# Modulation products of a two-layer diffusion trunk: how four column groups share the sum, and which engine turns the result

## The chip, the cores and the metric

The kernel runs on one core of a Trainium2 chip. The metric is the time of one execution on the device, in microseconds (us), the median over several runs. The core's engines work side by side, each in its own order, and wait for each other by semaphores: TensorE (PE in the profile; PEld is its loading of weights), VectorE (DVE), ScalarE (ACT), GpSimd (POOL), and SyncE (SP), which issues most DMA transfers. TensorE writes its results into eight banks of 128 partitions by 512 float32 elements.

## What is computed

One inference step of a trunk of two layers over 384 tokens (128 of context, 256 latent), with model width 1024, all in float32. Layer 0 mixes tokens by a gated linear recurrence in 8 heads (HGRN2), layer 1 by differential attention in 8 heads; each is followed by a mixture of 16 experts. What the change touches is the modulation: for each layer a vector of 6144 values, for the context and for the latent tokens, that shifts, scales and gates the features.

```python
def modulation(cvec, w_ada, b_ada):
    m = jax.nn.silu(cvec) @ w_ada + b_ada
    return jnp.split(m, 6, axis=-1)
```

So there are two conditioning vectors of 1024 features (one for the context, one for the latent tokens), and for each layer a matrix of 1024 x 6144. The values are wanted with the feature on the partition, as they scale and shift tiles that have features on the partitions.

## The kernel before

The matrix of a layer is cut into 12 blocks of 512 columns, 24 blocks in all, of 2 MB each. SyncE loads each block into one of the slots of a ring: 128 partitions, 8 chunks of 512 columns, each chunk one eighth of the 1024 features. `cT` holds silu(c) for each chunk as 32 columns, of which two are used, for the two vectors.

`modulation_products` multiplies a block. TensorE's array is used in four groups of 32 columns, and group g writes partitions 32g to 32g+31 of a bank. Group g takes the chunks 2g and 2g+1, with all 512 columns of the block as the moving operand; so the bank holds four part sums, each with two rows of use, and the feature lies along the bank. ScalarE then copies the bank to SBUF (`raw_out`, L1207; `early_raw`, L1361; `late_raw`, L1368). TensorE transposes the copy in four pieces of 128x128 into another bank (`turn_rows`, L537), and VectorE sums over the groups (`turned_columns`, L1538) and adds the bias (L1539) into `adaln`. Semaphores count it: `mod_raw` the copies, `mod_T` the turns, `mod_cols` the finished blocks.

The blocks are spread over the program, each engine's order written out by hand:

- The opening does blocks 0, 2, 1 and 3 of layer 0 (`first_block`, `first_turn`), between the turns of the features and the first projections of head 0 (`proj`, L893).
- The scans of heads 0 to 7 (`scan`) follow. A scan begins with the product of q and kd (L918), which raises `lev_f`. Then come seven levels, between which TensorE puts in the next head's projections piece by piece (`following`, L893 and L902). At its end stands a modulation product of blocks 4 to 11 (`ada_block`). The turn of that block stands near the start of the next scan, behind the product of q and kd. VectorE's part of it stands behind its copies of the head before (L1975), of v (L1921) and the product of q and f (L1923), and behind the wait for `lev_f`.
- Head 7 has no next head. In the place of the projections stand four early blocks of layer 1 (`early_part`), whose turned values VectorE takes after the scan.
- The g products (`g_tile`, L1019) follow, then the output and the experts of layer 0.
- In layer 1's attention there are 24 units (8 heads of three tiles). The remaining eight blocks of layer 1 go one to a head: the product at the second tile (`late_product`), the turn at the third (`late_turn`), VectorE's part at the first tile of the next head. TensorE's scores (L1118), its transposes of the probabilities (L1127) and its products with v (L1138) stand around them, ScalarE's exponentials (L1488) between.

Of the kernel before, what the change touches and what calls it, by code (L numbers as in the profile page):

```python
# [25 lines left out]
ALU = mybir.AluOpType  # L26
# [6 lines left out]
P = 128  # L33
# [105 lines left out]
def trunk(nc, a, out):  # L139
    with ExitStack() as ctx:  # L140
# [45 lines left out]
        def down_rows(slot):  # L186
# [18 lines left out]
            mod_raw=("mod_raw", 0, 12), mod_T=("mod_T", 0, 12),  # L205
# [16 lines left out]
        def need(eng, n, name, count):  # L222
# [7 lines left out]
            "states", "o_done", "o_out", "silu_g", "g_mm", "gated", "state_out",  # L230
            "next_raw", "next_T")}
# [17 lines left out]
        EARLY_SLOTS = ((4, 4, 240), (0, 5, 96), (5, 4, 272), (4, 5, 256))  # L249
        FIRST_BLOCKS = (0, 2, 1, 3)  # L250
# [268 lines left out]
        def _(pe):  # L519
# [15 lines left out]
            def turn_rows(raw, b, to):  # L535
                for j in range(4):
                    last = nc.tensor.transpose(bank[to][:, j * P:(j + 1) * P], raw[:, b, j * P:(j + 1) * P], ident)  # L537
                return last

            def turn_mod(n, blk, raw, b, to, count):  # L540

                need(pe, n, "mod_raw", count)
                turn_rows(raw, b, to).then_inc(S[n]["mod_T"], 1)
# [7 lines left out]
            def first_turn(at, raw):  # L551

                if at >= 1:
                    need(pe, 0, "mod_cols", at)
                turn_mod(0, None, raw, at % 2, 7, at + 1)
# [10 lines left out]
            def early_product(blk):  # L566
# [7 lines left out]
            def early_turn(blk):  # L574

                pe.wait_ge(hg["next_raw"], blk + 1)
                turn_rows(HG["sg"], blk % 2, (1, 2, 3, 0)[blk]).then_inc(hg["next_T"], 1)

            def early_part(part):

                if part == 0:
# [12 lines left out]
                elif part == 6:  # L594
                    early_turn(3)
# [1683 lines left out]
```

## Time and profile before

| | us |
|---|---|
| median of 3 runs | 1181.83 |
| lowest and highest run | 1177.47, 1183.61 |
| span of the profiled execution (its page gives no other time for it) | 1179.7 |
| TensorE matmuls busy | 1110.8 (94%) |
| TensorE weight loads busy | 659.2 (56%) |
| VectorE busy | 414.1 (35%) |
| ScalarE busy | 229.0 (19%) |
| GpSimd busy | 128.1 (11%) |

The span runs from the first to the last instruction of one profiled execution. A row of the profile names the line of the kernel, the engine, the operation, what it writes and reads (by the program's names), the shapes, and the count. Idle time ahead of an operation is given with what ended it ("releaser"). A float32 matmul shows as two records.

### The profile page before, as it was taken

What the parts mean: (1) busy time and instruction counts of PE and PEld (TensorE: products, weight loads), DVE (VectorE), ACT (ScalarE), POOL (GpSimd) and SP (SyncE); (2) the same over time, 40 slices, a digit from 0 to 9 for tenths busy, and PEclk for the clock granted to TensorE, in tenths of its full rate; (3) what the DMA queues carried; (4) which work ended last, traced back from release to release, by engine and by line L of the source; (5) the groups of instructions that cost most, each with busy time, mean ns of one, the idle gap of its engine ahead of it and who ended that gap; (6) DMA issues with size and microseconds to landing.
All of it is one profiled execution on the core that took longest, in us unless ns stands there. A gap on an engine that the chain in (4) does not pass through costs nothing.

```text
span 1179.7 us, 19786 instructions
## 1 busy us (share of the span) xinstructions
PE 1110.8 (94%) x8488; PEld 659.2 (56%) x8488; DVE 414.1 (35%) x1058; ACT 229.0 (19%) x530; POOL 128.1 (11%) x226
## 2 busy tenths in 40 slices
PE   4999999998999999999998899989989899999996
PEld 2666666665444666666563444434545756666552
DVE  2155555655712340000113654307843320000104
ACT  3111101101211411111111311126632311111110
POOL 0343433433100000000002000000000000000003
PEclk9999999999999999999999999999999899999999
DMA  9985444446941579999999942246751499999996
GB/s 345 307 277 157 115 144 144 144 144 216 379 160 67 179 277 422 426 426 426 427 424 339 389 167 76 89 161 215 282 218 44 155 378 429 426 425 424 426 418 228
DMA packets 101888, 321.26 MB, mean 272 GB/s; under 512 B 3985, under 2 KB 39105, under 8 KB 86433
## 3 DMA queue, kind: packets, MB, share of 16 engines
q1 hardware_dynamic: 93296, 298.05, 66.0%
q0 software_dynamic: 3248, 10.87, 2.7%
q10 hardware_dynamic: 5248, 10.98, 2.4%
q8 instruction: 71, 1.16, 0.4%
q14 instruction: 25, 0.20, 0.0%
HBM read 305.73 MB, written 14.16 MB: 271 GB/s over the span
## 4 chain that ended last, share of the span: by engine, by line
PE 74%; DMA 15%; DVE 4%; issue 2%; ACT 2%; SPq 2%; POOL 1%; POOLq 0%; ACTq 0%; DVEq 0%
PE bank L741 14%; PE bank L893 11%; PE bank L1088 11%; DMA ring<-in_moe_w_down 8%; PE bank L636 7%; PE bank L763 6%; PE bank L730 4%; PE bank L902 4%; PE bank L1019 4%; PE bank L531 3%; DMA ring<-in_moe_w_up 3%; DMA ring<-in_w_ada 2%; PE bank L918 2%; PE bank L622 1%; DMA ring<-expert_rows,moe_row 1%
## 5 line engine op out<-in xcount | busy, mean ns | idle before, releaser
L741 PE MATMUL bank<-ring,xn 128*64 128x256 f32 x1536 | 170.3, 380 | 4.6 <-DMA ring<-in_moe_w_up 4.2
L741 PEld LDWEIGHTS bank<-ring,xn 128*64 128x64 f32 x1536 | 110.0, 137 | 67.8 <-DMA ring<-in_moe_w_up 7.3
L893 PE MATMUL bank<-uT,ring 128*128 128x384 f32 x384 | 135.0, 496 | 0.0
L1088 PE MATMUL bank<-ring,uT 128*128 128x512 f32 x288 | 128.7, 601 | 4.6 <-DMA ring<-in_attn_w_qkv 3.0
L1802 DVE TENSOR_TENSOR moe_hh<-xn,bank 128x256 f32<-128x256 f32 x32 | 13.5, 421 | 299.0 <-ACT xn L1281 298.9
L1088 PEld LDWEIGHTS bank<-ring,uT 128*128 128x128 f32 x288 | 54.0, 192 | 69.0 <-issue 64.7
L893 PEld LDWEIGHTS bank<-uT,ring 128*128 128x128 f32 x384 | 69.3, 190 | 41.2 <-issue 1.1
L763 PE MATMUL bank<-ring,xn 128*64 128x512 f32 x384 | 85.5, 596 | 1.8 <-ACT xn L1287 1.6
L636 PE MATMUL bank<-ring,uT 128*128 128x512 f32 x192 | 84.0, 593 | 0.0
L730 PE MATMUL bank<-moe_g,moe_h 128*128 128x128 f32 x672 | 82.5, 281 | 0.8 <-DVE moe_g L1692 0.8
L730 PEld LDWEIGHTS bank<-moe_g,moe_h 128*128 128x128 f32 x672 | 78.7, 195 | 5.8 <-issue 5.8
L1913 DVE COPY_PREDICATED hg_att<-masks,bank 128x384 f32<-128x384 uint8 x104 | 60.0, 576 | 0.0
L636 PEld LDWEIGHTS bank<-ring,uT 128*128 128x128 f32 x192 | 35.9, 190 | 42.3 <-issue 42.3
L741 PE MATMUL bank<-moe_ring,xn 128*64 128x256 f32 x512 | 57.1, 380 | 2.1 <-DMA moe_ring<-in_moe_w_up 1.8
L531 PE MATMUL bank<-ring,cT 128*32 128x512 f32 x384 | 52.1, 665 | 5.4 <-DMA ring<-in_w_ada 5.3
L763 PEld LDWEIGHTS bank<-ring,xn 128*64 128x64 f32 x384 | 26.8, 137 | 51.6 <-issue 48.3
L1281 ACT ACTIVATE xn<-bank 128x256 f32<-128x256 f32 x32 | 12.3, 383 | 203.1 <-PE bank L741 203.1
L741 PEld LDWEIGHTS bank<-moe_ring,xn 128*64 128x64 f32 x512 | 37.0, 137 | 22.8 <-issue 3.0
L902 PE MATMUL bank<-ring,uT 128*128 128x128 f32 x384 | 47.2, 277 | 0.0
L2208 POOL DMA_DIRECT2D token_table<-moe_h x6 | 3.3, 557 | 403.1 <-ACT moe_h L1226 403.1
L2225 POOL TENSOR_TENSOR moe_flag<-con 128x1 f32<-128x1 f32 x2 | 0.4, 193 | 419.2 <-DMA ring<-in_moe_w_down 419.2
L902 PEld LDWEIGHTS bank<-ring,uT 128*128 128x128 f32 x384 | 44.7, 192 | 0.6
(289 smaller groups left out, 1304.2 us busy)
## 6 DMA issues: line engine op xcount, KB each, us to landing
ring<-in_w_ada SPq DMA_DIRECT2D x24, 2048.0 KB, 10.0
ring<-in_moe_w_gate SPq DMA_DIRECT2D x24, 2048.0 KB, 18.5
ring<-in_moe_w_up SPq DMA_DIRECT2D x24, 2048.0 KB, 22.2
ring<-in_moe_w_down SPq DMA_DIRECT2D x20, 2048.0 KB, 25.2
ring<-in_hgrn_w_in SPq DMA_DIRECT2D x32, 512.0 KB, 7.8
moe_ring<-in_moe_w_gate SPq DMA_DIRECT2D x8, 2048.0 KB, 22.3
moe_ring<-in_moe_w_up SPq DMA_DIRECT2D x8, 2048.0 KB, 25.3
moe_ring<-in_moe_w_down SPq DMA_DIRECT2D x8, 2048.0 KB, 21.6
```

The lines of the kernel that those rows point to most:

```text
L531: last = mm(bank[to][32 * g:32 * g + 32, :], cT[:, 2 * g + r, :], cols(slot)[:, 2 * g + r, :], start=(r == 0), stop=(r == 1))
L636: last = mm(bank[4 + half][:, :], uT[:, k, t * P:(t + 1) * P], cols(slot)[:, k, :], start=(k == 0), stop=(k == KC - 1))
L730: last = mm(bank[half][:, k * P:(k + 1) * P], m["h"][:, t, (4 * half + k) * P:(4 * half + k + 1) * P], m["g"][:, t, :, :], start=(t == 0), ...
L741: last = mm(bank[2 + e][64 * g:64 * g + 64, 256 * part:256 * part + 256], m["xe"][:, k, 64 * e:64 * e + 64], cols(slot)[:, k, 256 * g:256 ...
L763: last = mm(bank[5 + 2 * half][64 * e:64 * e + 64, :], m["hT"][:, e, j, 64 * g:64 * g + 64], rows_of[e][:, g, j, 512 * half:512 * half + 512],
L893: last = mm(to[:, 0:TOK], w[:, k, f, :], uT[:, k, :], start=(k == 0), stop=(k == KC - 1))
L902: last = mm(bank[3][:, t * P:(t + 1) * P], uT[:, k, t * P:(t + 1) * P], w[:, k, 1, :], start=(k == 0), stop=(k == KC - 1))
L918: last = mm(to[g * size:(g + 1) * size, here], lhs[:, here], rhs[:, here], start=True, stop=True)
L1019: last = mm(bank[4 + half][:, :], uT[:, k, t * P:(t + 1) * P], cols(2 + half)[:, k, :], start=(k == 0), stop=(k == KC - 1))
L1088: last = mm(bank[b % 2][:, :], uT[:, k, t * P:(t + 1) * P], cols(slot)[:, k, :], start=(k == 0), stop=(k == KC - 1))
L1802: v.tensor_tensor(m["hh"][:, e, :], m["sg"][:, e, :], bank[2 + e][:, 256:512], ALU.mult)\
L1913: return v.copy_predicated(HG["att"][:, :].rearrange("p (t n) -> p t n", t=T), mask, src[:, 0:TOK].rearrange("p (t n) -> p t n", t=T))
```

## The change

The products are cut the other way. Each column group now goes through all eight chunks and sums them in its part of the bank. It does so for a quarter of the block's columns: group g takes, of each run of 128 columns, the 32 columns from 32g on. The moving operand thus has 128 columns in four runs of 32, and a block takes 32 instructions in place of 8. Only 128 columns of the bank are written, and the sums are whole.

VectorE then turns the bank itself, in blocks of 32x32, from the bank to SBUF (`v.transpose`). Row r of group g's part and column 32j + l become partition 32g + l and column 32j + r: the feature 128j + 32g + l lies on partition 32g + l. It then adds the bias. ScalarE's copies (`raw_out`, `early_raw`, `late_raw`), TensorE's turns and VectorE's sum over the groups are gone, with the semaphores `mod_raw`, `mod_T` and two of the early blocks.

Since VectorE reads the bank that the product wrote, TensorE waits for `mod_cols` before it writes there again. The early products have four banks, the first blocks two in turn.

```diff
             def modulation_products(slot, to):
 
-                for r in range(2):
+                for k in range(KC):
+                    weights = cols(slot)[:, k, :].rearrange("p (j g l) -> p g j l", j=4, g=4)
                     for g in range(4):
-                        last = mm(bank[to][32 * g:32 * g + 32, :], cT[:, 2 * g + r, :], cols(slot)[:, 2 * g + r, :],
-                                  start=(r == 0), stop=(r == 1))
+                        last = mm(bank[to][32 * g:32 * g + 32, 0:P], cT[:, k, :], weights[:, g, :, :],
+                                  start=(k == 0), stop=(k == KC - 1))
                 return last
...
-            def first_block(at, raw):
-
-                if at >= 1:
-                    need(pe, 0, "mod_raw", at)
-                ada_block(FIRST_BLOCKS[at], 0, 6)
+            def first_block(at):
+
+                if at >= 2:
+                    need(pe, 0, "mod_cols", at - 1)
+                ada_block(FIRST_BLOCKS[at], 0, 6 + at % 2)
...
                 pe.wait_ge(full[0][slot], landed)
-                if blk >= 1:
-                    pe.wait_ge(hg["next_raw"], blk)
-                modulation_products(slot, 0).then_inc(used[0][slot], 1)
+                modulation_products(slot, EARLY_BANKS[blk]).then_inc(used[0][slot], 1)
...
                 if h >= 1:
-                    need(pe, 1, "mod_raw", h)
+                    need(pe, 1, "mod_cols", EARLY + h)
                 modulation_products(slot, 4).then_inc(used[1][slot], 1)
...
                 if before is not None:
-                    turn_mod(0, None, raw, 1 - b, 6, before + 5)
+                    need(pe, 0, "mod_cols", before + 5)
                 if following:
                     following(0)
...
             scan(7, 1, 3, early_part, 6)
-            turn_mod(0, 11, raw, 1, 6, 12)
+            need(pe, 0, "mod_cols", 12)
...
-            def block_columns(n, blk, to, count):
-
-                need(dve, n, "mod_T", count)
-                turned_columns(n, blk, to)
-
-            def turned_columns(n, blk, to):
-
+            def block_columns(n, blk, to, slot, uses, turned):
+
+                dve.wait_ge(used[n if blk >= EARLY else 0][slot], uses)
+                own(v.transpose(turned, bank[to][:, 0:P]))
                 bias = bias_col[:, 48 * n + 4 * blk:48 * n + 4 * blk + 4].unsqueeze(2).broadcast_to([P, 4, 2])
-                parts_of = bank[to][:, :].rearrange("p (j g r) -> p j r g", j=4, g=4)[:, :, 0:2, :]
-                own(v.tensor_reduce(adaln[:, n, blk, :, :], parts_of, X_AXIS, ALU.add))
-                v.tensor_tensor(adaln[:, n, blk, :, :], adaln[:, n, blk, :, :], bias, ALU.add).then_inc(S[n]["mod_cols"], 1)
+                v.tensor_tensor(adaln[:, n, blk, :, :], turned.rearrange("p (j r) -> p j r", j=4)[:, :, 0:2], bias, ALU.add)\
+                    .then_inc(S[n]["mod_cols"], 1)
```

The order on TensorE shows where the waits stand. The lines of the changed kernel have other numbers: L874 there is L918 here (products of q and kd and of the levels), L849 is L893 (projections), L972 is L1019 (g products), L1070, L1090 and L1079 are L1118, L1138 and L1127 (attention).

At the start of head 1's scan TensorE's rows before the change are these, with the semaphores that an instruction waits for in brackets:

```order
L918 MATMUL bank<-hg_q,hg_kd 32x32 [waits hg_att,hg_kd,hg_q_ready]
L918 MATMUL bank<-hg_q,hg_kd 32x32 x11
L537 MATMUL bank<-con,hg_raw 128x128 [waits mod_raw]
L537 MATMUL bank<-con,hg_raw 128x128 x3
L893 MATMUL bank<-uT,ring 128x384 [waits hg_q_ready,full0_4]
L893 MATMUL bank<-uT,ring 128x384 x3
```

And of the change, at the same place:

```order
L874 MATMUL bank<-hg_q,hg_kd 32x32 [waits hg_att,hg_kd,hg_q_ready]
L874 MATMUL bank<-hg_q,hg_kd 32x32 x11
L849 MATMUL bank<-uT,ring 128x384 [waits hg_q_ready,full0_4,mod_cols]
L849 MATMUL bank<-uT,ring 128x384 x3
L874 MATMUL bank<-hg_qaf,hg_kf 32x32 [waits hg_free_f,hg_qa_f]
```

The turn is gone, and the first projection waits for VectorE's finished block, which itself waits for the products of q and kd just ahead.

At the end of head 7's scan TensorE went from the last products of the states, by the turn of block 11, to the g products:

```order
L988 MATMUL bank<-hg_s,hg_qaf 128x128
L989 MATMUL bank<-hg_s,hg_qab 128x128
L537 MATMUL bank<-con,hg_raw 128x128 [waits mod_raw]
L537 MATMUL bank<-con,hg_raw 128x128 x3
L1019 MATMUL bank<-ring,uT 128x512 [waits full0_2]
L1019 MATMUL bank<-ring,uT 128x512 x7
```

Now there is a wait in its place:

```order
L943 MATMUL bank<-hg_s,hg_qaf 128x128
L944 MATMUL bank<-hg_s,hg_qab 128x128
L972 MATMUL bank<-ring,uT 128x512 [waits full0_2,mod_cols]
L972 MATMUL bank<-ring,uT 128x512 x7
L574 MATMUL bank<-hg_s,con 128x512 [waits diag]
```

The count that it waits for is 12 of `mod_cols`, which the four early blocks of layer 1 raise as well, ahead of block 11.

In the attention, at the second tile of head 1, TensorE's rows were these (L531 is the modulation product, in both kernels):

```order
L1127 MATMUL bank<-con,uT 128x128 [waits at_diff]
L531 MATMUL bank<-ring,cT 32x512 [waits mod_raw,full1_4]
L531 MATMUL bank<-ring,cT 32x512 x7
L1118 MATMUL bank<-at_kT,at_qT 128x128 [waits at_probs]
L1118 MATMUL bank<-at_kT,at_qT 128x128
L1138 MATMUL bank<-at_v,uT 128x128 [waits at_o_out,at_aT_ready]
L1127 MATMUL bank<-con,uT 128x128 [waits at_diff]
L1127 MATMUL bank<-con,uT 128x128 x2
L537 MATMUL bank<-con,at_mod 128x128 [waits mod_raw,mod_cols]
L537 MATMUL bank<-con,at_mod 128x128 x3
L1118 MATMUL bank<-at_kT,at_qT 128x384 [waits at_probs]
```

And now:

```order
L1079 MATMUL bank<-con,uT 128x128 [waits at_diff]
L531 MATMUL bank<-ring,cT 32x128 [waits mod_cols,full1_4]
L531 MATMUL bank<-ring,cT 32x128 x31
L1070 MATMUL bank<-at_kT,at_qT 128x128 [waits at_probs]
L1070 MATMUL bank<-at_kT,at_qT 128x128
L1090 MATMUL bank<-at_v,uT 128x128 [waits at_o_out,at_aT_ready]
L1079 MATMUL bank<-con,uT 128x128 [waits at_diff]
L1079 MATMUL bank<-con,uT 128x128 x2
L1070 MATMUL bank<-at_kT,at_qT 128x384 [waits at_probs]
```

The product waits for VectorE's block of the head before in place of ScalarE's copy, and no turn stands ahead of the next scores.

## Rows read from the trace of the kernel before

**Rows 1.** The page: its span, and each engine's busy time, share and instructions.
```profile
span 1179.7 us, 19786 instructions
...
PE 1110.8 (94%) x8488; PEld 659.2 (56%) x8488; DVE 414.1 (35%) x1058; ACT 229.0 (19%) x530; POOL 128.1 (11%) x226
```

**Rows 2.** Windows, busy us of each engine and granted clock: scans of heads 1, 6.
```profile
87.00:118.80 31.80, 31.77 (x447) 21.52 (x449) 18.33 (x43) 3.32 (x7) 12.33 (x23) 1.00 0.54 170
...
246.00:277.80 31.80, 31.77 (x443) 21.52 (x442) 18.30 (x43) 3.32 (x7) 12.31 (x23) 1.00 0.37 131
```

**Rows 3.** Timeline, start and length in us: head 1's scan begins.
```profile
86.94 0.40 PE L918 MATMUL bank<-hg_q,hg_kd 128*32 128x32 f32 x24
...
87.27 0.66 PE L537 MATMUL bank<-con,hg_raw 128*128 128x128 f32 x4
...
87.65 2.24 PEld L893 LDWEIGHTS bank<-uT,ring 128*128 128x128 f32 x8
...
88.45 0.18 DVE L1538 TENSOR_REDUCE adaln<-bank 128x8 f32<-128x32 f32 x1
...
88.67 0.17 DVE L1539 TENSOR_TENSOR adaln<-adaln,bias_col 128x8 f32<-128x8 f32 x1
```

**Rows 4.** Timeline: one modulation product, then full-array work.
```profile
79.90 1.92 PE L531 MATMUL bank<-ring,cT 128*32 128x512 f32 x16
...
80.36 0.13 PEld L531 LDWEIGHTS bank<-ring,cT 128*32 128x32 f32 x4 [0.30 <-issue]
...
81.92 0.14 PEld L969 LDWEIGHTS bank<-con,hg_kf 128*128 128x128 f32 x1
...
82.03 0.14 PEld L969 LDWEIGHTS bank<-con,hg_kb 128*128 128x128 f32 x1
```

**Rows 5.** Timeline: products of 32 columns, each with its own weights.
```profile
90.43 0.28 PEld L918 LDWEIGHTS bank<-hg_qaf,hg_kf 128*32 128x32 f32 x24 [0.54 <-issue]
...
90.62 0.34 PEld L918 LDWEIGHTS bank<-hg_qab,hg_kb 128*32 128x32 f32 x24
```

**Rows 6.** Single lines on VectorE: shortest, median and longest in ns.
```profile
L1538 DVE TENSOR_REDUCE adaln<-bank x24: 180/183/192, 19.5 to 862.6; 128x8 f32<-128x32 f32 x24
...
L1968 DVE COPY hg_sout<-bank x16: 279/286/292, 84.4 to 302.9; 128x128 f32<-128x128 f32 x16
...
L1975 DVE COPY xn<-bank x8: 556/557/558, 87.0 to 305.4; 128x384 f32<-128x384 f32 x8
```

**Rows 7.** Timeline: the last first block, and the turn behind it.
```profile
33.93 1.92 PE L531 MATMUL bank<-ring,cT 128*32 128x512 f32 x16 [1.13 <-DMA ring<-in_w_ada]
...
38.47 0.60 PE L537 MATMUL bank<-con,hg_raw 128*128 128x128 f32 x4
```

**Rows 8.** Timeline: the third early product's weight load, in head 7's scan.
```profile
287.99 0.16 PEld L531 LDWEIGHTS bank<-ring,cT 128*32 128x32 f32 x8 [0.72 <-DMA ring<-in_w_ada]
```

**Rows 9.** Windows of 2 us around that product.
```profile
286.00:288.00 2.00, 0.65 (x40) 0.42 (x26) 1.88 (x6) 0.00 (x0) 0.61 (x3) 1.00 1.06 390
...
290.00:292.00 2.00, 1.94 (x57) 1.18 (x48) 0.65 (x3) 0.60 (x1) 0.38 (x1) 0.50 0.68 246
```

**Rows 10.** Timeline: head 7's scan ends, the g products begin.
```profile
305.56 0.30 PEld L1019 LDWEIGHTS bank<-ring,uT 128*128 128x128 f32 x2
...
305.91 0.18 DVE L1538 TENSOR_REDUCE adaln<-bank 128x8 f32<-128x32 f32 x1
```

**Rows 11.** Timeline: one head of the attention, 8.1 us from product to product.
```profile
806.28 0.18 DVE L1538 TENSOR_REDUCE adaln<-bank 128x8 f32<-128x32 f32 x1
...
806.41 1.93 PE L531 MATMUL bank<-ring,cT 128*32 128x512 f32 x16
...
808.41 0.60 ACT L1368 ACTIVATE at_mod<-bank 128x512 f32<-128x512 f32 x1 [1.30 <-PE bank L531]
...
809.34 0.60 PE L537 MATMUL bank<-con,at_mod 128*128 128x128 f32 x4
...
810.18 0.92 PE L1118 MATMUL bank<-at_kT,at_qT 64*128 64x384 f32 x4 [0.23 <-ACT uT L1488]
```

More of the change, by code:

```diff
@@ L860, in _ @@
             pe.wait_ge(c_steps, 2)
[L861 to L864 removed]
+            first_block(0)
+            first_block(1)
             first_features(0)
[L866 to L867 removed]
+            first_block(2)
             need(pe, 0, "uT_act", 1)
@@ L966, in scan @@
                 pe.wait_ge(hg["qa_b"], h * 8 + 8)
-                need(pe, 0, "mod_cols", h + 4)
                 for n, (k, t) in enumerate(((kf, 0), (kb, 0), (kf, 1), (kb, 2))):
@@ L1200, in modulate @@
                     last.then_inc(S[n][name], 1)
-            def raw_out(n, raw, b, to, slot, uses, turned):
-                act.wait_ge(used[0][slot], uses)
-                if turned is not None:
-                    need(act, n, "mod_T", turned)
-                A(raw[:, b, :], bank[to][:, :], ACT.Copy).then_inc(S[n]["mod_raw"], 1)
             def gate_out(n, which, q, src):
@@ L1325, in _ @@
             for half in range(2):
-                for at_block in (2 * half, 2 * half + 1):
-                    raw_out(0, HG["raw"], at_block % 2, 6, FIRST_BLOCKS[at_block], 1, at_block - 1 if at_block >= 2 else None)
                 need(act, 0, "mod_ready", half + 1)
@@ L1348, in head_out, with rest_out @@
                 A(HG["kb"][:, b, :], bank[2][:, 0:TOK], ACT.Sigmoid, scale=-1.0).then_inc(hg["zb_ready"], 1)
-            def rest_out(h, b, turn):
+            def rest_out(h):
                 act.wait_ge(hg["kbT"], h + 1)
                 A(HG["kbT"][:, :, :], bank[6][:, :], ACT.Copy).then_inc(hg["kbT_ready"], 1)
-                raw_out(0, HG["raw"], b, 5, b, turn + 2, h + 3)
-            def early_raw(blk):
-                slot, before, _ = EARLY_SLOTS[blk]
-                act.wait_ge(used[0][slot], before + 1)
-                if blk >= 2:
-                    act.wait_ge(hg["next_T"], blk - 1)
-                A(HG["sg"][:, blk % 2, :], bank[0][:, :], ACT.Copy).then_inc(hg["next_raw"], 1)
-            def late_raw(h):
-                act.wait_ge(used[1][3 + h % 2], h // 2 + 2)
-                if h >= 2:
-                    need(act, 1, "mod_T", h - 1)
-                A(AT["mod"][:, h % 2, :], bank[4][:, :], ACT.Copy).then_inc(S[1]["mod_raw"], 1)
             head_out(0, 0, None)
@@ L1372, in _ @@
                 head_out(i * 2 + 1, 1, i * 2)
-                rest_out(i * 2, 0, i)
+                rest_out(i * 2)
                 head_out(i * 2 + 2, 0, i * 2 + 1)
-                rest_out(i * 2 + 1, 1, i)
+                rest_out(i * 2 + 1)
             head_out(7, 1, 6)
-            rest_out(6, 0, 3)
-            for blk in range(EARLY):
-                early_raw(blk)
-            rest_out(7, 1, 3)
+            rest_out(6)
+            rest_out(7)
             act.wait_ge(hg["states"], 8)
@@ L1933, in scan @@
                 if before is not None:
-                    block_columns(0, before + 4, 6, before + 5)
+                    block_columns(0, before + 4, 5, 1 - b, before // 2 + 2, HG["raw"][:, 1 - b, 0:P])
                 take(bank[4], 2 * LEVELS).then_inc(hg["free_f"], 1)
```

72 lines of the change are left out of this document (14 added, 58 removed).

## The prediction

> **What bounds the kernel now.** I read the page first. The span is 1179.7 us, and TensorE's matmuls fill 1110.8 us of it, 94%, while VectorE, ScalarE and GpSimd stand at 35% and less [rows 1]. So what the change takes from ScalarE is worth something only where TensorE waits for it, and what it does to TensorE's order counts almost everywhere. The share is an average, so I next cut the span into stages, by windows. In the scan of one head of the first layer TensorE is busy 31.77 of 31.80 us, and heads 1 and 6 read alike [rows 2]: there is no slack there to hide a stall, and VectorE, busy 18.3 us of the 31.8, always has room. Two other places differ. In head 7's scan, where the four early products of layer 1 stand in place of the next head's projections, TensorE at last waits for the weights: the load of the third product comes 0.72 us late behind a DMA [rows 8]. And in the attention the chain runs through all three engines in turn, with TensorE released by ScalarE in the middle of each head [rows 11]. Those stages, with the opening and the hand-over to the g products, are where the 24 modulation blocks stand; the experts of both layers hold none.
>
> **The product itself.** Before, it is 8 instructions, which the trace shows as 16 records of 512 columns, and takes 1.92 us; the weights of four column groups load in 0.13 us after 0.30 of idle, so a round of four groups takes 0.43 us, four rounds make 1.72, and 0.20 us is the end of the last [rows 4]. After, it is 32 instructions, thus 64 records of 128 columns: the same 8192 columns. A full-array piece of 128 columns follows the one before it after 0.11 us [rows 4]; if four groups still share a round, 16 rounds make 1.76 us, and with the same end 1.96. That fresh weights for each small piece don't break the sharing I take from the products of 32 columns: 24 weight loads of their own kind start and are followed by the next 24 after 0.19 us, 0.008 us each [rows 5]. So I take +0.04 us for each product, for some 15 of the 24 that lie on the path: **+0.6 us**. The bounds: nothing below, since the columns are the same; above, the load of four groups, 0.13 us [rows 4], laid bare in each of the 16 rounds, +2.1 us a product (a rival below). That the moving operand is read in four runs of 32 elements is a thing no row shows; it is inside those bounds.
>
> **The turn.** The four transposes of TensorE go: from 87.27 to the next weight load at 87.65, 0.38 us [rows 3]. So does ScalarE's copy of 0.60 us [rows 11]. VectorE's sum over the groups, 0.183 us, becomes a turn of 128 columns from the bank. No row has that operation. Its floor is the sum it replaces, its ceiling I set at the copy of three times the width, 0.557; it is nearest to the copy of 128x128 from a bank, 0.286, which I take [rows 6]. The addition of the bias stays, 0.17, 0.04 us behind [rows 3].
>
> **Where TensorE now waits.** In a scan TensorE used to turn a bank that ScalarE had copied long before, and went on. Now its first projection behind the kd products (the first of eight such records) waits for mod_cols, and VectorE reaches that block only after copying out the last head, v, and making q times f: at 88.45 [rows 3]. With 0.286 for the turn, 0.04, 0.17 and about 0.05 for the signal (an estimate, from the 0.04 on VectorE itself), TensorE goes on at 89.00 where it went on at 87.65: 1.35 us later, the 0.38 saved already counted. Behind it stand all the head's projections and its seven levels, for which VectorE and GpSimd wait; since TensorE is full, nothing gives it back. Heads 1 to 6: 6 x 1.35 = **+8.1 us**.
>
> In head 7 the same wait comes, but in front of an early product. By the same working it starts 1.15 us later than now; the levels between it and the third early product lose up to that much, and that product needs its weights, which land no earlier than before [rows 8]. So the DMA hides it: **0**. If that cover were gone it would cost 1.2 us. The turns that leave this scan save nothing, as the levels there wait for VectorE, which is busy 1.88 of 2 us ahead of the product [rows 9].
>
> At the end of head 7 the last turn, and with it TensorE's next weight load at 305.56, is replaced by a wait for the twelfth count of mod_cols. VectorE's first early block of layer 1 already gives that count: its operation at 305.91 [rows 10], then 0.286 + 0.04 + 0.17 + 0.05, is 306.46: **+0.9 us**, in front of the g products, which run back to back.
>
> **The opening.** The second first block may now follow the first without the copy, but its weights come by the same DMA; and the fourth waits for its own at 33.93 in any case [rows 7]. What is left on the path behind that is the turn at 38.47, which pushed the projections by some 0.38 us, as in the scans [rows 3, 7]: **-0.4 us**. The scale and shift are ready sooner, but the projections ahead of their use fill that time.
>
> **The attention.** Here both ends move. The product of the next head must wait for VectorE's block of the head before: from 806.28, 0.286 + 0.04 + 0.17 + 0.05, so it starts at 806.83, where now it starts at 806.41 [rows 11]: +0.42, and +0.04 for its length. In return ScalarE's copy at 808.41 no longer stands before the exponentials, and the turn at 809.34 goes; the scores that follow start at 810.18, released by ScalarE [rows 11]. After, ScalarE is done with the exponentials its copy's 0.60 us sooner, at 809.6, and no longer binds; TensorE goes from its last transposes of probabilities to the scores directly, at 809.34 + 0.46 = 809.80. That is 0.38 us earlier a head with the product's length in it; without it (it is counted above) 0.42. Seven heads of this kind give 2.9; the first, which has no wait in front, the turn's 0.4; and the last block, which VectorE turns between the heads and the gates, takes 0.1 more: **-3.2 us**.
>
> **The sum.** +0.6 + 8.1 + 0 + 0.9 - 0.4 - 3.2 = +6.0 us. The profiled execution's span is 1179.7 us; its page gives no time of its own around it, and the median of the three runs, 1181.83, is 2.1 us above. With +6.0 the span would be 1185.7 and the time **1187.8 us**, 0.5% slower. A measurement of this kernel can tell about 0.5% (5.9 us) from no change, so this stands just at that edge.
>
> **The rivals.**
> *The weight loads of the narrow groups don't hide.* The reason for it: there are four times as many loads, and each covers itself with a quarter of the columns. Each round would then show the load of four groups, 0.13, beside its 0.11 us [rows 4]: 16 x 0.24 = 3.8 us a product, +1.9 against 1.92. With some 19 of 24 on the path (those that hide behind DMA in the opening and in head 7 left out), +36 us on top of the rest: about 1224. Against it: the load at 80.36 ran while the product's matmuls ran [rows 4], and the products of 32 columns take a new weight load every 0.008 us [rows 5].
> A rule of the Trainium skill stands on this rival's side: TensorE: Matmul & The Clock Gate, Part 3, under "The mechanism", says that weight loads overlap matmuls in flight only where the row group differs, and here all use all rows. The trace doesn't agree as far as different column groups go: those loads at 80.36 overlap. By the rule the sum would be the rival's, by the rows it is mine.
>
> *VectorE's turn is dear.* At 0.557 us [rows 6] each of the six scans, the end, and the seven heads lose 0.27 us more: 14 x 0.27 = +3.8, and 1191.6.
>
> *TensorE's clock falls.* Ahead of the third early product TensorE was busy 0.65 of 2 us, and in 290 to 292 the granted clock was 0.50 (1.2 GHz of 2.4) [rows 9]. After, TensorE waits longer than the 1.13 us of now ahead of 33.93 [rows 7], and has less to do in head 7's scan. If the fourth first block, 1.92 us, and some of what follows then ran at half speed, that would cost some 2 us there, and 1 in head 7: 1190.8.
>
> *Not slower: the attention hides its wait.* The place is the wait of 0.42 us ahead of a head's product. If VectorE were done with the block by the time TensorE has turned the probabilities, which now comes 0.13 us behind the block's start (806.28 and 806.41 [rows 11]), the product would start as it does now, and a head would gain 0.80 us in place of 0.38: 7 x 0.42 = 2.9 more, so +3.1 and 1184.9, within 0.5%. As the forecast stands at the edge, it decides from 0.02 us a head on. For it: ScalarE's copy is gone, and the operations ahead of the block might come sooner. Against it: the block stands behind the product of probabilities that TensorE itself waits for, and its own working takes 0.5 us. To be faster by 5.9 us, the six scans would have to cost nothing besides; TensorE's 31.77 of 31.80 us [rows 2] speaks against that.
>
> **How the numbers follow.** My forecast, some 3 to 9 us slower: 0.64. Turn dear or clock lower: 0.15. Loads that don't hide: 0.09. The attention's wait hidden: 0.07. A gain for a reason not seen here: 0.05. The range takes in upwards the dear turn and the lower clock together (+6.0 + 3.8 + 3 = +12.8, so 1194.6) and the 2 us by which the runs before spread; downwards the hidden wait with the turn at its floor (0.10 less in 14 places, +3.1 - 1.4 = +1.7, so 1183.5), and 3 us, as those runs went 4 below their median: 1180 to 1197. Slower by over 0.5%: half of the forecast and all that lies above, 0.56; within 0.5%: the other half and the hidden wait, 0.39; faster by over 0.5%: 0.05.
>
> **What the profile after would show.** A scan's period of 33.1 us in place of 31.80, with TensorE idle ahead of the first projection and VectorE's addition named as what ended it. Products of 64 records in 1.9 to 2.0 us; 3 us and more would be the loads. The turn at about 0.29 us on VectorE. The third early product still released by a DMA. About 0.9 us of wait ahead of the g products. Heads of the attention every 7.7 us in place of 8.1, with a wait of 0.4 us for VectorE ahead of each product. I am wrong if the period of a scan doesn't grow, or if the products don't take the time that their columns set.

## The result, and the profile after

The changed kernel takes 1198.49 us (median of 4 runs, 1196.52 to 1201.57) where the kernel before took 1181.70 in the same measurement: a ratio of 1.0131, interval [1.0102, 1.0160]. The forecast was 1187.8, within 1180 to 1197. Slower was right; +6.0 us was not, it is +16.8.

The profiled execution is the longest of the four. Its page (the span, and busy time of each engine):

```profile
span 1199.7 us, 21841 instructions
...
PE 1109.4 (92%) x9544; PEld 692.8 (58%) x9544; DVE 417.0 (35%) x1058; ACT 217.5 (18%) x506; POOL 128.6 (11%) x226
```

Against [rows 1] TensorE is busy 1.4 us less in a span that is 20.0 us longer, so it stands idle 21.4 us longer: most of the loss is idle time. Yet 24 turns of some 0.38 us [rows 3] are gone from its work, 9 us by an estimate, so part of what is left runs slower. Cut at the same places of the program, the two profiled executions differ so:

| stretch | before, us | after, us | difference | forecast |
|---|---|---|---|---|
| start to the first products of q and kd (head 0) | 54.61 | 56.88 | +2.3 | -0.3 |
| head 1's products of q and kd to head 7's (six scans) | 190.87 | 199.20 | +8.3 | +8.3 |
| head 7's products of q and kd to the g products | 27.86 | 32.28 | +4.4 | +1.0 |
| first to last late product of the attention | 58.46 | 57.95 | -0.5 | -2.7 |
| all the rest | | | +5.5 | -0.3 |

**The scans.** The windows of heads 1 and 6 (us; busy time of PE, PEld, DVE, ACT, POOL; granted clock; DMA share; GB/s), and the start of head 1's scan in the timeline:

```profile
89.24:122.44 33.20, 31.48 (x487) 22.39 (x487) 18.00 (x43) 2.83 (x6) 12.54 (x23) 1.00 0.53 161
255.24:288.44 33.20, 31.48 (x487) 22.39 (x487) 18.46 (x43) 2.83 (x6) 12.34 (x23) 1.00 0.36 128
```
```profile
89.24 0.40 PE L874 MATMUL bank<-hg_q,hg_kd 128*32 128x32 f32 x24
...
90.75 0.31 DVE L1450 STREAM_TRANSPOSE hg_raw<-bank 128x128 f32<-128x128 f32 x1
91.09 0.17 DVE L1452 TENSOR_TENSOR adaln<-hg_raw,bias_col 128x8 f32<-128x8 f32 x1
...
91.32 2.52 PE L849 MATMUL bank<-uT,ring 128*128 128x384 f32 x7 [1.68 <-DVE adaln L1452]
```

A scan takes 33.20 us in place of 31.80 [rows 2]. The first projection's matmuls start 2.08 us behind the products of q and kd; before, its weights began to load 0.71 us behind them [rows 3]. VectorE's bias addition ends the wait, as foretold. VectorE's turn is this line (shortest, median, longest in ns, first and last start):

```profile
L1450 DVE STREAM_TRANSPOSE hg_raw<-bank x16: 305/309/318, 17.5 to 321.9; 128x128 f32<-128x128 f32 x16
```

**The product.** In head 7's scan, timeline of TensorE:

```profile
290.52 1.95 PE L531 MATMUL bank<-ring,cT 128*32 128x128 f32 x64 [1.68 <-DVE adaln L1452]
...
295.83 0.19 PE L874 MATMUL bank<-hg_qab,hg_kb 128*32 128x32 f32 x1 [0.96 <-DVE hg_att L1828]
...
298.89 0.49 PE L874 MATMUL bank<-hg_qab,hg_kb 128*32 128x32 f32 x20 [2.87 <-issue]
...
301.07 0.55 PE L874 MATMUL bank<-hg_qab,hg_kb 128*32 128x32 f32 x24 [1.31 <-POOL hg_kb L2100]
301.41 3.79 PE L531 MATMUL bank<-ring,cT 128*32 128x128 f32 x64
```

A product of 64 records takes 1.95 us at full clock, as worked out from [rows 4, 5]. But the second row and the third belong to one group of 24 records of the same level: TensorE runs the first, and then stands for 2.87 us with nothing to wait for ("issue"). Such a stretch is in no place of head 7's scan before. Behind it the granted clock is 0.60 from 298 to 302 us and 0.55 from 302 to 306, so mostly at 1.2 GHz, and the third early product takes 3.79 us.

That product is not released by a DMA, as the prediction had it: it follows a group that waited for GpSimd. Its weights had landed at 298.93, 10.5 us behind the scan's products of q and kd (10.1 before); it starts 13.0 us behind them, where it was 10.2 [rows 8]. So the weights are 0.3 us later in this scan, and TensorE 2.8.

**The opening.** The third and the fourth of the first blocks (timeline; the fourth stood in [rows 7]):

```profile
26.07 1.95 PE L531 MATMUL bank<-ring,cT 128*32 128x128 f32 x64 [1.98 <-DMA ring<-in_w_ada]
...
35.00 2.77 PE L531 MATMUL bank<-ring,cT 128*32 128x128 f32 x64 [2.71 <-DMA ring<-in_w_ada]
```

Both wait for their weights, and these land 1.1 us later than before (24.93 and 33.93). The DMA queue that carries instructions gives a hint; these are its lines on the pages of before and of after (packets, MB, share):

```profile
q8 instruction: 71, 1.16, 0.4%
```
```profile
q8 instruction: 80, 1.31, 0.5%
```

Nine more packets of 16.4 KB stand beside 2055 more instructions on the page. One packet of this queue starts in the opening between 22 and 24 us; before, none starts there from 1 to 36 us.

**The hand-over and the attention.** The first g products, and a head of the attention:

```profile
320.72 1.55 PE L972 MATMUL bank<-ring,uT 128*128 128x512 f32 x3 [1.07 <-DVE adaln L1452]
```
```profile
826.35 0.33 PE L1079 MATMUL bank<-con,uT 128*128 128x128 f32 x1
826.53 0.31 DVE L1450 STREAM_TRANSPOSE at_mod<-bank 128x128 f32<-128x128 f32 x1
...
826.87 0.17 DVE L1452 TENSOR_TENSOR adaln<-at_mod,bias_col 128x8 f32<-128x8 f32 x1
...
827.18 1.96 PE L531 MATMUL bank<-ring,cT 128*32 128x128 f32 x64 [0.51 <-DVE adaln L1452]
...
835.23 1.03 PE L531 MATMUL bank<-ring,cT 128*32 128x128 f32 x29 [0.58 <-DVE adaln L1452]
```

The g products start 1.46 us behind the last products of the states, where it was 0.66: +0.8, the forecast's +0.9. A head of the attention takes 8.05 us against 8.10 [rows 11], not 7.7.

**The rest.** A window of layer 0's routing shows where most of these 5.5 us went. The first row is of the kernel before, the second of the changed one, at the same place counted from the g products:

```profile
405.00:421.00 16.00, 14.65 (x115) 13.63 (x115) 8.31 (x36) 6.69 (x11) 2.28 (x4) 0.89 0.29 114
```
```profile
420.00:436.00 16.00, 15.72 (x77) 15.31 (x76) 7.35 (x33) 5.16 (x9) 1.08 (x2) 0.52 0.28 110
```

TensorE is busy nearly all the time, at a granted clock of 0.52 (nearly all at 1.2 GHz) where it was 0.89. Nothing that the change touches stands there; how far it belongs to the kernel stays open below.

### The profile page after: what moved, and what is told of

The parts are those of the page before. It is cut to its first block, busy times and chain, and to the rows that moved or that the text cites. A ratio compares the mean times of both kernels' runs of the same rounds, so it can differ in the third digit from the quotient of the medians.

```text
span 1199.7 us, 21841 instructions
## 1 busy us (share of the span) xinstructions
PE 1109.4 (92%) x9544; PEld 692.8 (58%) x9544; DVE 417.0 (35%) x1058; ACT 217.5 (18%) x506; POOL 128.6 (11%) x226
## 3 DMA queue, kind: packets, MB, share of 16 engines
q8 instruction: 80, 1.31, 0.5%
## 4 chain that ended last, share of the span: by engine, by line
PE 56%; DMA 13%; DVE 3%; ACT 1%; issue 1%; POOL 0%; POOLq 0%; ACTq 0%; DVEq 0%
PE bank L700 14%; PE bank L1040 11%; PE bank L595 7%; PE bank L722 6%; DMA ring<-in_moe_w_down 6%; PE bank L689 4%; PE bank L972 3%; DMA moe_ring<-in_moe_w_up 3%; DMA moe_ring<-in_moe_w_down 3%; PE bank L531 2%; PE bank L1090 1%; PE bank L1070 1%; PE bank L581 1%; PE bank L574 1%; DMA ring<-in_attn_w_qkv 1%
## 5 line engine op out<-in xcount | busy, mean ns | idle before, releaser
L849 PE MATMUL bank<-uT,ring 128*128 128x384 f32 x384 | 136.3, 500 | 10.1 <-DVE adaln L1452 10.1
L849 PEld LDWEIGHTS bank<-uT,ring 128*128 128x128 f32 x384 | 69.8, 191 | 52.3 <-DVE adaln L1452 10.8
L1040 PEld LDWEIGHTS bank<-ring,uT 128*128 128x128 f32 x288 | 54.2, 193 | 69.7 <-issue 65.1
L531 PE MATMUL bank<-ring,cT 128*32 128x128 f32 x1536 | 54.5, 300 | 15.7 <-DMA ring<-in_w_ada 10.0
L595 PEld LDWEIGHTS bank<-ring,uT 128*128 128x128 f32 x192 | 35.9, 190 | 42.8 <-issue 42.1
L531 PEld LDWEIGHTS bank<-ring,cT 128*32 128x32 f32 x1536 | 46.6, 121 | 20.2 <-issue 15.0
```

The source lines that it names most:

```text
L531: last = mm(bank[to][32 * g:32 * g + 32, 0:P], cT[:, k, :], weights[:, g, :, :], start=(k == 0), stop=(k == KC - 1))
L595: last = mm(bank[4 + half][:, :], uT[:, k, t * P:(t + 1) * P], cols(slot)[:, k, :], start=(k == 0), stop=(k == KC - 1))
L849: last = mm(to[:, 0:TOK], w[:, k, f, :], uT[:, k, :], start=(k == 0), stop=(k == KC - 1))
L1040: last = mm(bank[b % 2][:, :], uT[:, k, t * P:(t + 1) * P], cols(slot)[:, k, :], start=(k == 0), stop=(k == KC - 1))
```

## The experiments

Theory: besides the waits for VectorE, the four times as many instructions of the products cost time, because they are fetched by DMA and compete with weights that are loaded at 390 GB/s. Rival: all of the loss is the waits and the clock. Ratios are to the kernel before, on the same chip; its medians beside them were 1184.69 us (17 runs; first four experiments) and 1183.91 us (23 runs; last four).

**Scan's wait moved.** The wait goes from the start of the scan to the first write into the bank that VectorE reads.

```diff
-                if before is not None:
-                    need(pe, 0, "mod_cols", before + 5)
                 if following:
                     following(0)
...
                         pe.wait_ge(hg["free_b"], h * PAIRED + n)
+                        if n == 0 and before is not None:
+                            need(pe, 0, "mod_cols", before + 5)
                         blocks3(bank[5], kb, HG["qab"], 32).then_inc(hg["lev_b"], 1)
```

> The changed kernel with one edit: in a scan TensorE's wait for mod_cols stands no longer ahead of the next head's first projection, but ahead of level 0's first write into bank 5, the bank that VectorE still reads. Theory: the wait at the scan's start costs 1.40 us in each of heads 1 to 6 and nothing gives it back, so a scan's period falls from 33.20 to about 31.8 us and the time by 8.4 us, from 1198.5 to about 1190; the rest of the loss (opening, head 7, hand-over) stays. Rival: the first level then waits for VectorE's copy of bank 4, which the turn delays as well; the period stays above 32.8 and the time above 1195.

Measured: 1188.59 us, ratio 1.0047 [1.0022, 1.0073], so 10 us of the loss come back. The windows of heads 1 and 6:

```profile
89.47:120.92 31.45, 31.42 (x488) 22.39 (x487) 18.45 (x43) 2.83 (x6) 12.32 (x23) 1.00 0.54 170
246.76:278.22 31.46, 31.43 (x488) 22.40 (x487) 18.45 (x43) 2.83 (x6) 12.32 (x23) 1.00 0.38 135
```

A scan takes 31.46 us, 0.35 less than before: TensorE's turn is saved (0.38), and the wait is hidden behind the projections. Six times 1.74 us are 10.4. The expectation had put the period at 31.8 and forgot that saving. The rival is out. And from the g products to the end, where this kernel has the code of the changed one, it takes 873.9 us, as the kernel before (874.0), against 879.0 in the profile above: the code behind the g products can run as fast as before. It did so once; the other profiles with this code there have 876.4, 880.4 and 882.9 us (8 instructions, light loads, changed kernel again).

**Two banks in the attention.**

```diff
-                if h >= 1:
-                    need(pe, 1, "mod_cols", EARLY + h)
-                modulation_products(slot, 4).then_inc(used[1][slot], 1)
+                if h >= 2:
+                    need(pe, 1, "mod_cols", EARLY + h - 1)
+                modulation_products(slot, 4 + h % 2).then_inc(used[1][slot], 1)
...
-                block_columns(1, EARLY + h, 4, 3 + h % 2, h // 2 + 2, AT["mod"][:, h % 2, 0:P])
+                block_columns(1, EARLY + h, 4 + h % 2, 3 + h % 2, h // 2 + 2, AT["mod"][:, h % 2, 0:P])
```

> The changed kernel with one edit: in the attention the late products go to banks 4 and 5 in turn, so that a product waits for the block of two heads before. Theory: the wait ahead of the product (0.51 us in the rows, 0.66 with the start that it delays) is on the path; a head falls from 8.05 to about 7.4 us, and the time by 4.6 us, to about 1194. Rival: VectorE or ScalarE binds the head once TensorE comes earlier; a head stays at 7.9 us or more and the time above 1197.

Measured: 1197.88 us, ratio 1.0112 [1.0085, 1.0140]. Two products of the attention that follow each other in this kernel:

```profile
830.81 1.95 PE L531 MATMUL bank<-ring,cT 128*32 128x128 f32 x64
...
838.27 0.42 PE L531 MATMUL bank<-ring,cT 128*32 128x128 f32 x8
```

No wait, and 7.4 us a head: the wait was on the path, and from the first product to the last it takes 54.12 us in place of 57.95. The median is only 0.6 us below that of the changed kernel, and the rival's sign (above 1197) came true; the two ratios differ by 0.2%, less than their intervals, so the gain of 3.8 us is shown by the profile and not by the medians.

**The kernel before with 32 instructions.** Its product in pieces of 128 columns, nothing else.

```diff
-                for r in range(2):
-                    for g in range(4):
-                        last = mm(bank[to][32 * g:32 * g + 32, :], cT[:, 2 * g + r, :], cols(slot)[:, 2 * g + r, :],
-                                  start=(r == 0), stop=(r == 1))
+                for j in range(4):
+                    here = slice(j * P, (j + 1) * P)
+                    for r in range(2):
+                        for g in range(4):
+                            last = mm(bank[to][32 * g:32 * g + 32, here], cT[:, 2 * g + r, :], cols(slot)[:, 2 * g + r, here],
+                                      start=(r == 0), stop=(r == 1))
```

> The kernel before with each product cut into 32 instructions of 128 columns in place of 8 of 512, the same sums in the same bank, turned and added up as before. Theory of the prediction: only the length of a product counts, 0.04 us each, so the time stays within 1 us of 1181.7 and the first products of q and kd start at 54.6 as before. Rival: four times the instructions have a price of their own where DMA is busy, as TensorE's stream has to be fetched by DMA: a weight block of the opening lands some 1 us later, an idle stretch of over 1 us without a wait shows in the scan of head 7, and the time is 2 to 6 us longer.

Measured: 1192.97 us, ratio 1.0076 [1.0054, 1.0099]: 8.3 us in the medians, 9 by the ratio, for the number of instructions alone. Rows of its opening (third and fourth block) and of its head 7:

```profile
26.34 1.96 PE L533 MATMUL bank<-ring,cT 128*32 128x128 f32 x64 [1.75 <-DMA ring<-in_w_ada]
...
35.32 3.12 PE L533 MATMUL bank<-ring,cT 128*32 128x128 f32 x64 [2.25 <-DMA ring<-in_w_ada]
```
```profile
288.77 1.51 PE L533 MATMUL bank<-ring,cT 128*32 128x128 f32 x24 [2.17 <-issue]
...
295.13 3.28 PE L533 MATMUL bank<-ring,cT 128*32 128x128 f32 x60 [1.69 <-issue]
```

The weights land 1.4 us later, the "issue" idle is there, now inside products, and head 7 takes 32.13 us to the g products (27.86 before). The scans between take 31.83 to 31.94 us (31.81 before) and the heads of the attention 8.13 (8.10): there a product in pieces costs some 0.03 us, as the prediction had it. So the price is not one of every product. In this profile the opening takes 3.0 us more and head 7 4.3, the two places where the DMA is busy all the time beside the products (share 1.05 in the opening before, 1.06 in [rows 9]); both have half clock in them (the 3.12 and 3.28 us above).

**The changed kernel with 8 instructions.** The product of before in the kernel after; three quarters of each sum are left out.

```diff
-                for k in range(KC):
-                    weights = cols(slot)[:, k, :].rearrange("p (j g l) -> p g j l", j=4, g=4)
-                    for g in range(4):
-                        last = mm(bank[to][32 * g:32 * g + 32, 0:P], cT[:, k, :], weights[:, g, :, :],
-                                  start=(k == 0), stop=(k == KC - 1))
+                for r in range(2):
+                    for g in range(4):
+                        last = mm(bank[to][32 * g:32 * g + 32, :], cT[:, 2 * g + r, :], cols(slot)[:, 2 * g + r, :],
+                                  start=(r == 0), stop=(r == 1))
```

> The changed kernel with each product done by 8 instructions of 512 columns as before the change, all else (waits, VectorE's turn) as after it; it leaves out the sum over three quarters of the chunks, so routing may differ and only the time up to the g products is compared. Theory of the instruction stream: the 2.87 us idle stretch of head 7's scan goes and the fourth block of the opening lands about 1 us earlier, so the g products start 3 to 5 us earlier than at 320.7. Rival: the waits for mod_cols and the clock make both losses, and the g products start within 1 us of 320.7.

Measured: 1194.92 us, ratio 1.0077 [1.0050, 1.0105]. The third and fourth block of the opening, and the third early product:

```profile
24.65 1.92 PE L530 MATMUL bank<-ring,cT 128*32 128x512 f32 x16 [0.53 <-DMA ring<-in_w_ada]
...
33.68 3.48 PE L530 MATMUL bank<-ring,cT 128*32 128x512 f32 x16 [2.62 <-DMA ring<-in_w_ada]
```
```profile
296.82 3.32 PE L530 MATMUL bank<-ring,cT 128*32 128x512 f32 x16
```

The weights are back at the times of before, no such idle stretch is in head 7, and the g products start at 317.3 us, 3.4 earlier than in the profile after, as the theory had it: 1.4 in the opening, 1.8 in head 7. The third early product starts 10.0 us behind the products of q and kd, as before the change. Half clock is here too (3.48 and 3.32 us a product, and 3.62 for the fourth early one), so that is no mark of the narrow products, and these two early products, 2.1 us longer together than before, go with the 1.8 us by which head 7 is still longer up to the last products of the states than in the kernel before.

**Light loads in head 7.** The four early blocks load an eighth of their weights.

```diff
                 src = a["w_ada"][n].rearrange("(p k) (b n) -> p k b n", k=KC, b=12)
+                if n == 1 and blk < EARLY:
+                    sp.dma_start(cols(slot)[:, 0:1, :], src[:, 0:1, blk, :]).then_inc(full[layer][slot], 16)
+                    return
```

> The changed kernel with the loads of layer 1's four early blocks cut to one chunk of eight (0.25 MB in place of 2 MB each); the products run as before on what else is in the slots, so seven eighths of these weights are left out, and only head 7's scan is compared. Theory: the idle stretch comes from instructions that TensorE waits for behind these loads; with the queues nearly empty it goes, and the scan from its products of q and kd to its last output products takes 28.5 us or less in place of 30.6. Rival: TensorE's sequencer can't feed that many small instructions whatever the loads do; an idle stretch of over 1.5 us without a wait stays.

Measured: 1197.92 us (two runs; only head 7 counts). Head 7's scan, from the products of q and kd to the last output products, in this kernel and in the changed one:

```profile
287.12:313.85 26.73, 17.04 (x643) 15.08 (x643) 17.10 (x43) 1.16 (x2) 10.93 (x22) 1.00 0.37 124
```
```profile
288.44:319.03 30.59, 18.73 (x643) 16.73 (x643) 17.52 (x43) 1.16 (x2) 10.90 (x22) 0.89 0.73 263
```

The same 643 records need 3.9 us less, and the longest "issue" idle of TensorE's matmuls is 0.60 us. TensorE can be fed that fast; the stretch comes with the loads. The trace shows the link: the same packet of the instruction queue (the 31st) starts 4.3 us behind the products of q and kd here, and 7.9 us behind them in the changed kernel, inside its idle stretch. The third early product starts 9.9 us behind them and not 13.0, so some 3 of the 3.9 us are the stretch; in the rest is the granted clock, 1.00 in place of 0.89.

**The changed kernel again.** Nothing edited.

> The changed kernel once more, with a profile of its own. Theory: the 2 to 3 us idle stretch in the middle of a level of head 7 and the later weights of the opening come again, as they come from the kernel; the stretch of low granted clock in layer 0's routing (419 to 436 us in the profile of after) does not come at that length, as it differs from run to run. Rival: both come again, and the routing belongs to the loss. Ratio to the kernel before 1.011 to 1.014 by both.

Measured: 1200.34 us, ratio 1.0138 [1.0102, 1.0174]. In head 7 the idle time is split in two:

```profile
296.76 0.39 PE L874 MATMUL bank<-hg_qab,hg_kb 128*32 128x32 f32 x23 [1.91 <-issue]
...
303.07 0.43 PE L531 MATMUL bank<-ring,cT 128*32 128x128 f32 x8 [1.06 <-issue]
```

It comes from the kernel; in the opening the third block starts at 26.25. In the routing the clock is low again, less deep (a window of 16 us at 0.75 in place of 0.52), so neither side of the expectation is borne out there. From the g products to the end this execution took 882.9 us. In it TensorE stood 4.96 us ahead of 676 ("issue"), before layer 1's first projections, where it waits 2.95 us for weights in the kernel before and 3.25 in the profile above.

**All three waits moved.** The two edits above, and the wait ahead of the g products goes down to the second of them, with the count that block 11 gives.

```diff
-            need(pe, 0, "mod_cols", 12)
...
                 m = 2 * t + half
+                if m == 1:
+                    need(pe, 0, "mod_cols", 12 + EARLY)
```

> The changed kernel with all three waits for mod_cols moved: that of the scans down to bank 5's first write, two banks in the attention, and the one behind head 7 down to the second g product, with the count of 16 that block 11 gives. Theory: the gains add up, 10 us from the scans (as measured), 2 to 4 from the attention, 0.9 at the g products; the time is 2 us above to 2 us below that of the kernel before, since the loss of the 32 instructions in the opening and in head 7 (some 6 us) stays. Rival: the attention's gain is taken back by later weight loads, and the time stays above the kernel before by as much as with the scan's wait alone (0.47%).

Measured: 1185.00 us, ratio 1.0007 [0.9984, 1.0031], 15 us better than the changed kernel in the same measurement (1200.34) and level with the kernel before. The gains add up, and they show as one sum: no run has the wait at the g products moved alone. What the waits no longer cost now stands against what the instructions still do.

**Both kinds of product.** The first and the early blocks as before the change, the other 16 in the new way with the waits moved (the diff shows the core; ScalarE's copies and TensorE's turns of the 16 go as in the change).

```diff
+            def column_products(slot, to):
+                for k in range(KC):
+                    weights = cols(slot)[:, k, :].rearrange("p (j g l) -> p g j l", j=4, g=4)
+                    for g in range(4):
+                        last = mm(bank[to][32 * g:32 * g + 32, 0:P], cT[:, k, :], weights[:, g, :, :],
+                                  start=(k == 0), stop=(k == KC - 1))
+                return last
...
-                ada_block(b, turn + 1, 5)
+                pe.wait_ge(full[0][b], 16 * (turn + 2))
+                column_products(b, 5).then_inc(used[0][b], 1)
...
-                modulation_products(slot, 4).then_inc(used[1][slot], 1)
+                column_products(slot, 4 + h % 2).then_inc(used[1][slot], 1)
```

> The kernel before, with the first and the early blocks left as they are (8 wide instructions, ScalarE's copy, TensorE's turn), and blocks 4 to 11 of layer 0 and of layer 1 done in the new way with the three waits moved. Theory of the instruction stream: the opening stays at 54.6 us to the first products of q and kd and head 7 shows no idle stretch without a wait; a scan takes 31.46 us, the attention's heads 7.4; the time is 4 to 6 us below that of the kernel before. Rival: 32 instructions cost time everywhere, some 0.35 us a product (8.4 us over 24); then these 16 cost 5.6 us and the kernel is no faster than before.

Measured: 1180.55 us, ratio 0.9970 [0.9947, 0.9994]: faster than both kernels, by 3.4 us in the medians against the one before, a little less than the 4 to 6 expected. Scans of 31.45 us and heads of 7.4 are as expected. The opening took 56.04 in its profile, since the fourth block fell into half clock (3.55 us). The third early product:

```profile
287.91 3.64 PE L531 MATMUL bank<-ring,cT 128*32 128x512 f32 x16 [1.97 <-DMA ring<-in_w_ada]
```

It starts when the weights land, as before (287.99 [rows 8]), though the scan began 0.7 us earlier and had no turn in front: with wide products DMA does hide what comes ahead in head 7. Against the kernel with all three waits moved (1185.00) the eight wide products are worth 4.4 us, about half of what 24 narrow ones cost the kernel before; where the other half belongs no run shows.

## Why the prediction was wrong

- **The product, +0.6: this step failed.** Its length was right (1.95 us for 1.96), and so was the cost in the scans and in the attention. That a product costs no more than its length was wrong: 32 instructions in place of 8 cost 8 to 9 us in the kernel before, most of it at two places where the DMA is full with weights. What was missing in the working is where the instructions come from. The page of before had the row (q8, 71 packets, 1.16 MB); its cost was put at nothing without a reason. By that run it is 7.7 us too little, and with the attention below, 2.2 us, some 10 of the 10.8 us by which the sum was short.
- **Head 7, 0: failed by the same cause.** The DMA hides a later start of the products, as both kernels with wide early products show. It doesn't hide 2 to 3 us in which TensorE has nothing to issue: the third product then starts 2.8 us later against the scan's start than before, though its weights are there, and at half clock it takes 0.9 us more (3.79 for 2.89). Measured +3.6, and the hand-over +0.8 for +0.9.
- **The opening, -0.4: failed.** The turn's gain is there: from the end of the fourth product to the first products of q and kd it takes 18.3 us in the five profiles without the turn that stay at full clock there, and 18.8 before. But the third and fourth block's weights land later in each of the seven profiles with narrow products (the third is started at 26.01 to 26.47) than in the three with wide ones (24.65 to 24.93). In each of the seven an instruction packet starts between 22 and 24 us, and in none of the three does one from 1 to 36. Then the clock: the fourth product took 1.95 us in four of the seven profiles and 2.47 to 3.12 in three, the one shown among them, so +2.3 in the profiled run and +0.6 to +3.0 over the profiles. That rival (the clock) was named, and priced at 2 us. It falls on wide products too (3.48 and 3.55 us for the fourth), where the opening is 0.8 and 1.4 us longer than before, so the loss here is only in part the instructions.
- **The scans, +8.1: right, by the mechanism that was named.** 1.39 us each, the product's length in it, for 1.35 + 0.04: VectorE reaches the block 1.51 us behind the products of q and kd, as before, the turn is 0.305 us and not 0.286, the signal some 0.06.
- **The attention, -3.2: mis-sized.** The gain of ScalarE's copy was there: from a product to the long scores it takes 3.06 us (827.18 to 830.24) where it took 3.77 [rows 11], 0.71 of the 0.80 expected. The wait was sized too small: with 0.14 us from the addition's end to the product (826.87 + 0.17 to 827.18) where 0.05 was put, a turn 0.02 longer, and a block that starts 0.06 later against TensorE's last transposes, it is 0.58 and not 0.42; and from the long scores to the next head's product go 0.66 us more than before. A head gains 0.05, not 0.38. The rival of the hidden wait is what two banks make of it.
- **The rivals.** Loads that don't hide: out. The Trainium skill, TensorE: Matmul & The Clock Gate, Part 3, "The mechanism", says that loads overlap only where the row group differs; by it a product would take 3.8 us, and the measured 1.95 us decides against it here, where only the column group differs. A dear turn (0.557): out, 0.305.
- **What stays open.** The mean granted clock is 0.980 over the ten runs of the changed kernel (0.975 to 0.984 each), and 0.985 to 0.986 over the 40 of the kernel before (0.980 to 0.991); every other kernel here has 0.979 to 0.983. So a lower clock goes with the change, also where the time is that of the kernel before (all three waits moved, 0.980). A product takes up to 3.79 us at half clock for 1.95, so that a mean lower by 0.0056 costs at most some 7 us of 1200, an estimate. It overlaps with what stands above: head 7 and the opening have half clock in them. The four stretches of the table make 14.5 of the 20.0 us between the two profiles; most of the rest is layer 0's routing at half clock. Why the clock is lower there, in code that the change doesn't touch, no run shows.

## What to carry over

Count a change's instructions by where they are issued, and look at those places for large loads: a program's instructions come by DMA too (80 packets here), and "issue" idle in the middle of a group can say that they are late. See whether a packet of the instruction queue starts there: the opening before has an "issue" idle of 1.43 us at 26.85 with none near it. Where a product's result moves to another engine, put the producer's wait at the next write of the bank, not where the old step stood, or take a second bank; here that was worth 15 us. And a change that loses as a whole can hold one that wins: used only where the loads beside it leave room (the DMA is 0.38 to 0.54 busy in the scans), it gives 0.3% (0.1 to 0.5 by the interval).

## What the hardware showed that was not expected

- One instruction packet is 16.4 KB (1.31 MB in 80). In the window of 296.0 to 296.5 us, inside the idle stretch, one packet starts; its line there gives its time as 13.1% of 16 engines' half microsecond, so 1.05 us of one DMA engine:

```profile
q8 instruction: 1, 0.02, 13.1%
```

 It starts at 296.36, and TensorE goes on 1.5 us after its end. The other "issue" stretches of over 1 us in head 7 end in the same way, 1.3 to 1.5 us behind the end of such a packet: seven of them, in five more profiles (changed kernel again, scan's wait, two banks, pieces, all waits). In the kernel before two packets start among the same loads (284 and 291 us) with no such stretch: it takes the loads and the many instructions together, as the kernel with 8 instructions and the one with light loads say too.
- In the opening the DMA engines are all busy (share 1.05 over the opening of the kernel before), so that one packet would delay a block of weights by about its 1.05 us is an estimate; measured were 1.1 to 1.8 us.
- The Trainium skill, Runtime: NRT & Kernel Launch, "Instruction fetch mechanics", says that instructions are fetched in blocks of 16 KiB by a DMA queue of the engine's own and calls the cost mostly hidden. The size agrees with 16.4 KB. Hidden it is in the scans and in the attention (0.03 us a product), and not beside the loads of head 7 at 390 GB/s, where the measurement decides: 1.1 to 3.2 us a stretch.
- VectorE's turn of 128x128 in 32x32 blocks from a bank takes 0.305 us, little more than a copy of that size (0.286 [rows 6]).
- Four column groups with loads of their own for each 128 columns run at the rate of 512: 64 records in 1.95 us.
